# A two-layer hybrid decoder step: a third buffer for the sample states, and three products moved to ScalarE

**Profiler page.** One profiled execution on the slowest core, in us unless ns is written; L12 is line 12 of the kernel. 1 busy time (PEld: TensorE's weight loads), 2 busy tenths in 40 slices (PEclk: granted clock), 3 DMA queues, 4 the chain that ended last, 5 costly groups with the idle time before them and its releaser, 6 DMA issues.

```text
span 6481.8 us, 66171 instructions; the slowest of 8 cores (6456.3 to 6481.8 us)
## 1 busy us (share of the span) xinstructions
PE 3405.6 (53%) x18336; PEld 1599.5 (25%) x18662; DVE 2537.3 (39%) x4718; ACT 1901.8 (29%) x3718; POOL 1474.7 (23%) x1741
## 2 busy tenths in 40 slices
PE   1633146463213655277527853576357644774377
PEld 1311023231102322133213321232123321332133
DVE  1464322135432314722463236423642255325531
ACT  0333002133210213432343234413441244224421
POOL 0033431103343111411141113211321122212221
PEclk6856578785556878588758885788568766887587
DMA  8503466871245772033102320132013311231023
GB/s 149 133 14 103 141 156 154 166 157 33 70 137 157 160 176 85 1 111 130 63 10 98 133 88 20 65 112 103 33 53 110 117 59 40 92 130 59 27 94 115
DMA packets 123785, 624.27 MB, mean 96 GB/s; under 512 B 14561, under 2 KB 20593, under 8 KB 58882
## 3 DMA queue, kind: packets, MB, share of 16 engines
q0 software_dynamic: 56592, 411.20, 24.2%
q1 hardware_dynamic: 66834, 208.83, 9.2%
HBM read 589.29 MB, written 153.24 MB: 115 GB/s over the span
## 4 chain that ended last, share of the span: by engine, by line
PE 34%; DVE 22%; DMA 14%; ACT 12%; issue 12%; POOL 3%; DVEq 1%; SPq 1%; ACTq 0%; POOLq 0%
PE psum L459 33%; DVE arena L513 14%; ACT arena L493 8%; DMA arena<-sssd 5%; DVE arena L519 5%; DMA arena<-wstr 3%; POOL arena L513 3%; ACT L493 2%; ACT arena L526 2%; DMA arena<-wada 1%; PE psum L463 1%; DMA wcache<-arena 1%; DVE arena L528 1%; DVEq L134 1%; DVE arena L676 1%
## 5 line engine op out<-in xcount | busy, mean ns | idle before, releaser
L459 PE MATMUL psum<-arena 128*128 128x512 bf16 (+9 forms) x17270 | 3279.0, 342 | 2570.0 <-DVE arena L513 879.9
L459 PEld LDWEIGHTS psum<-arena 128*128 128x128 bf16 (+1 forms) x17596 | 1496.1, 108 | 4305.5 <-issue 3164.9
L513 POOL TENSOR_TENSOR arena<-arena 128x512 f32<-128x512 f32 (+4 forms) x1120 | 1202.8, 1091 | 1985.3 <-DVE arena L513 808.7
L493 ACT ACTIVATE arena<-arena 128x512 bf16<-128x512 f32 (+8 forms) x925 | 550.1, 621 | 1966.3 <-PE psum L459 680.1
L513 DVE TENSOR_TENSOR arena<-arena 128x512 bf16<-128x512 bf16 (+8 forms) x1267 | 785.8, 635 | 849.2 <-ACT arena L493 609.4
L513 DVE TENSOR_TENSOR arena<-psum,arena 128x512 bf16<-128x512 f32 (+6 forms) x1244 | 653.7, 529 | 1008.7 <-PE psum L459 955.1
L493 ACT ACTIVATE arena<-psum,arena 128x128 bf16<-128x128 f32 (+3 forms) x1378 | 602.1, 439 | 950.4 <-PE psum L459 843.4
L519 DVE SCALAR_TENSOR_TENSOR arena<-arena 128x512 f32<-128x512 f32 (+2 forms) x778 | 568.9, 731 | 749.3 <-ACT arena L493 513.3
L493 ACT ACTIVATE arena<-psum 128x512 f32<-128x512 f32 (+5 forms) x536 | 272.0, 527 | 815.5 <-PE psum L459 615.0
L534 POOL DMA_DIRECT2D arena<-wcache x276 | 149.0, 540 | 1279.9 <-PE psum L459 1270.2
L463 PE MATMUL psum<-arena 128*128 128x128 bf16 (+4 forms) x1066 | 158.0, 286 | 502.3 <-DVE arena L528 249.7
(11 more groups left out here) (21 smaller groups left out, 177.6 us busy)
## 6 DMA issues: line engine op xcount, KB each, us to landing
arena<-wcache POOLq DMA_DIRECT2D x276, 1024.0 KB, 5.3
arena<-wstr POOLq DMA_DIRECT2D x92, 1024.0 KB, 15.1
wcache<-arena SPq DMA_DIRECT2D x92, 1024.0 KB, 11.0
arena<-sssd SPq DMA_DIRECT2D x128, 256.0 KB, 2.7
ssds<-arena SPq DMA_DIRECT2D x128, 256.0 KB, 2.0
arena<-wada POOLq DMA_DIRECT2D x24, 1024.0 KB, 22.3
scrST<-arena SPq DMA_DIRECT2D x10, 1024.0 KB, 3.9
arena<-xp SPq DMA_DIRECT2D x16, 512.0 KB, 4.2
```

Source lines behind the costliest of these rows:

```text
L459: e.matmul(o, lhsT=l, rhs=r, start=s, stop=t, skip_group_check=True),
L493: p.add("act", lambda e, o=out.ap, i=in_.ap, f=func, kw=kw: e.activation(out=o, in_=i, func=f, **kw), reads=reads, writes=writes)
L513: e.tensor_tensor(out=o, in0=i, in1=j, op=f), reads=reads, writes=writes)
```

**Old kernel.**

- time, two runs: 6484.25 and 6699.79 us (median 6592.02)
- profiled execution: 6483.42 us; span of its slowest core 6481.8 us
- busy share of the span: PE 53%, DVE 39%, ACT 29%, POOL 23%
- granted TensorE clock: 0.729 on that core
- chain that ended last, by engine: PE 34%, DVE 22%, DMA 14%, ACT 12%, issue 12%, POOL 3%
- state loads on that chain: DMA arena<-sssd 5%

**Task.**

```python
# prompt, per chunk of 128 tokens and head (ssd_scan)
acum   = cumsum(dt * a)
lmat   = exp(where(causal, acum[l] - acum[s], -inf))       # decay between two tokens
y_diag = einsum('lsn.., lsh, shp', C·B, lmat, x*dt)
y_off  = C @ h_prev * exp(acum);   h = h * exp(acum[-1]) + states
# sample, one token: state h is (32 heads, 64, 128) per sample and layer, read and written back
h_new = h * exp(dt * a) + (x * dt) ⊗ B
y     = sum(h_new * C, over the 128 states)
# both
y = (y + d_skip * x) * silu(z);   y = rms_norm(y) * ssd_norm_w
```

**Change tried.** The state loads get a third buffer, and a load is issued two pieces ahead, before the store of the piece at hand. In each piece the product x·dt ⊗ B, one GpSimd operation on 128x512, becomes four ScalarE copies of 128x128, each with a scale per partition. In `prep`, the product of the triangle with dt·a, also one GpSimd operation, becomes four ScalarE copies too. In `chunk_end_b`, the scaled evacuation of a PSUM bank, one VectorE operation on 128x512, becomes four ScalarE copies of 128x128. Two KB of SBUF go from the persistent region to the samples' region.

```diff
-    bufA = [s2([PP, 128], F32) for _ in range(2)]
+    bufA = [s2([PP, 128], F32) for _ in range(3)]
...
-                DMA("sp", A.ap.rearrange("p a n -> p (a n)"), sssd_d[l][:, hi, lo:hi_], f"sa{q}", writes=A.all().keys)
-                xcol = V(xdt_q.ap[:, hi * HP + pp * PP: hi * HP + pp * PP + PP], xdt_q.all().keys)
-                TT("pool", Bf.all(), xdt_q.all(), B_q.all(), ALU.mult, in0_ap=bc_last(xcol, NST), in1_ap=bc_mid(B_q.all(), PP))
-                STT("dve", A.all(), A.all(), dtq.v((4 + hi, 5 + hi)), Bf.all(), ALU.mult, ALU.add)
-                DMA("sp", ssds_d[l][:, hi, lo:hi_], A.ap.rearrange("p a n -> p (a n)"), f"so{q}", reads=A.all().keys)
-                TT("pool", Bf.all(), A.all(), C_q.all(), ALU.mult, in1_ap=bc_mid(C_q.all(), PP))
...
+        def load(n):
+            hi, pp, lo, hi_ = rng(n)
+            A = bufA[n % 3]
+            DMA("sp", A.ap.rearrange("p a n -> p (a n)"), sssd_d[l][:, hi, lo:hi_], f"sa{n % 3}", writes=A.all().keys)
+
+        load(0)
+        load(1)
+        for n in range(len(pieces)):
+            hi, pp, lo, hi_ = rng(n)
+            if n + 2 < len(pieces):
+                load(n + 2)
+            A = bufA[n % 3]
+            Bf = bufB[n % 2]
+            c0 = hi * HP + pp * PP
+            for i4 in range(PP):
+                ACT(Bf.v(i4, None), B_q.all(), AF.Copy, scale=V(xdt_q.ap[:, c0 + i4:c0 + i4 + 1], xdt_q.all().keys))
+            STT("dve", A.all(), A.all(), dtq.v((4 + hi, 5 + hi)), Bf.all(), ALU.mult, ALU.add)
+            DMA("sp", ssds_d[l][:, hi, lo:hi_], A.ap.rearrange("p a n -> p (a n)"), f"so{n % 3}", reads=A.all().keys)
+            TT("pool", Bf.all(), A.all(), C_q.all(), ALU.mult, in1_ap=bc_mid(C_q.all(), PP))
...
-            TT("pool", Rg[par].all(), triu, daall.v(c, None), ALU.mult, in0_ap=bc_mid(triu, 4),
-               in1_ap=bc_last(V(daall.ap[:, c, h0:h0 + 4], daall.v(c, None).keys), 128))
+            for e4 in range(4):
+                ACT(Rg[par].v(e4, None), triub, AF.Copy,
+                    scale=V(daall.ap[:, c, h0 + e4:h0 + e4 + 1], daall.v(c, None).keys))
...
-                TT("dve", yznT.v((4 * q4, 4 * q4 + 4), tok), PS(7), pcol.v(l, (NORMW + 4 * q4, NORMW + 4 * q4 + 4)), ALU.mult,
-                   in0_ap=PSA[:, 7, :].rearrange("p (a b) -> p a b", a=4),
-                   in1_ap=bc_last(pcol.v(l, (NORMW + 4 * q4, NORMW + 4 * q4 + 4)), 128))
+                for kk in range(4):
+                    kc = 4 * q4 + kk
+                    ACT(yznT.v(kc, tok), PS(7, kk * 128, kk * 128 + 128), AF.Copy,
+                        scale=pcol.v(l, (NORMW + kc, NORMW + kc + 1)))
```

More of the change, by code:

```diff
@@ L293, in build_program @@
     E = st.enter_context
-    P_BYTES = 92 * 1024
+    P_BYTES = 90 * 1024
     DYN_BYTES = 98 * 1024
-    SMP_BYTES = 16 * 1024
+    SMP_BYTES = 18 * 1024
     ARENA = P_BYTES + DYN_BYTES + SMP_BYTES
@@ L439, in build_program @@
                   + [f"i{i}" for i in range(12)]
-                  + ["sq0", "sq1", "sq2", "sq3", "sq4", "sq5", "sa0", "sa1", "so0", "so1", "sg0", "sg1", "sg2", "ss0", "ss1", "scv", "sd2d", "svs"])
+                  + ["sq0", "sq1", "sq2", "sq3", "sq4", "sq5", "sa0", "sa1", "sa2", "so0", "so1", "so2", "sg0", "sg1", "sg2", "ss0", "ss1", "scv", "sd2d", "svs"])
     dsems = {n: E(nc.semaphore("d_" + n)) for n in dsem_names}
@@ L794, in smp_ssd @@
            out_ap=xdt_q.ap.rearrange("p (i c) -> p i c", i=4))
[L795 to L803, removed]
-                DMA("sp", A.ap.rearrange("p a n -> p (a n)"), sssd_d[l][:, hi, lo:hi_], f"sa{q}", writes=A.all().keys)
-                xcol = V(xdt_q.ap[:, hi * HP + pp * PP: hi * HP + pp * PP + PP], xdt_q.all().keys)
-                TT("pool", Bf.all(), xdt_q.all(), B_q.all(), ALU.mult, in0_ap=bc_last(xcol, NST), in1_ap=bc_mid(B_q.all(), PP))
-                STT("dve", A.all(), A.all(), dtq.v((4 + hi, 5 + hi)), Bf.all(), ALU.mult, ALU.add)
-                DMA("sp", ssds_d[l][:, hi, lo:hi_], A.ap.rearrange("p a n -> p (a n)"), f"so{q}", reads=A.all().keys)
-                TT("pool", Bf.all(), A.all(), C_q.all(), ALU.mult, in1_ap=bc_mid(C_q.all(), PP))
-                p.add("dve", lambda e, o=y_q.ap[:, hi * HP + pp * PP: hi * HP + pp * PP + PP], i=Bf.ap:
-                      e.tensor_reduce(out=o, in_=i, axis=AX.X, op=ALU.add), reads=Bf.all().keys, writes=y_q.all().keys)
-                yield
@@ new lines, in smp_ssd, with rng @@
+        pieces = [(hi, pp) for hi in range(4) for pp in range(HP // PP)]
+        def rng(n):
+            hi, pp = pieces[n]
+            lo = (pp * PP) * NST
+            return hi, pp, lo, lo + PP * NST
+        def load(n):
[16 more added lines that the diff above has]
+            TT("pool", Bf.all(), A.all(), C_q.all(), ALU.mult, in1_ap=bc_mid(C_q.all(), PP))
+            p.add("dve", lambda e, o=y_q.ap[:, c0:c0 + PP], i=Bf.ap:
+                  e.tensor_reduce(out=o, in_=i, axis=AX.X, op=ALU.add), reads=Bf.all().keys, writes=y_q.all().keys)
+            yield
```

**Effect.** The kernel now needs 2.9% more time.

The changed kernel takes 6702.6 us (median): 1.029 times the time before, 95% interval 1.024 to 1.034. The profiled execution took 6694.6 us. In some executions of any of these kernels some cores get a lower clock and the time is longer: the ratios are of executions without it (6484 to 6563 us for the kernel before), and where a profiled one had it, its rows are of a core that kept its clock.

The account below looks back on a forecast made before the run. It took sample pieces to be bound by VectorE's loop once the load wait goes, and the mixer by ScalarE's order: 6484 - 100 + 240 = about 6625 us; predicted 6620, 6480 to 6750 in 8 of 10.

Parts of the forecast that it names:

- the mixer's loss: Mixer: copies moved onto ScalarE lengthen each chunk by 7.5 us, over 32 chunks 240 us lost.
- the samples' gain: Sample pieces: wait for the state load goes, 4.2 to about 3.1 us per piece; at most 135 us, counted as 100.
- the mixer's 7.5 us per chunk: Mixer: loss per chunk from ScalarE's added copies in items and at the chunk's end, with VectorE somewhat relieved.
- The slower evacuations: Mixer, chunk's end: four evacuations in one bank go from every 1.53 us to 2.6, 4 us more per chunk.
- Plain items: Mixer items: ScalarE's copies, matmul, exponentials and casts in order take 4.2 to 4.8 us, against VectorE's 4.15 or so.
- VectorE somewhat relieved: Mixer: relief of VectorE, allowed for in taking the loss as 7.5 us per chunk; no separate size given.
- The way to the other side: Mixer: VectorE's loop shortens without GpSimd's products, only 2 us lost per chunk, time about 6440 us; no separate chance given.
- the part that it wrote off: Sample pieces: some of the at most 135 us is lost as copies hold up ScalarE's evacuations, leaving 100.

**Why the prediction had the direction and not the sizes.**

The forecast was a loss, 6620 us, 2.1% over the profiled 6483 us before; measured were 6702.6 us, 1.029 times before. The direction was argued rightly: in the mixer, work moved to ScalarE costs more than the sample pieces save. Both terms of the sum were too kind to the change: the mixer's loss was put at 240 us and was 275, the samples' gain at 100 and was 68. Together that is 67 of the 71 us by which the span's growth (211 us) went past the forecast's sum (140).

- **The main cause, measured.** The eight mixers went from 181.4 to 215.8 us each, 275 us. With only the triangle products on ScalarE a mixer takes 208.4 us, with only the evacuation there 175.8, with neither 181.0. So the products cost 27.4 us per mixer, 219 us in all. The evacuation by itself gains about 5 us per mixer (of the 42 us over eight mixers, the core's span shows 18), and costs 7.4 when it comes on top of the products.
- **Why the products cost so much.** On GpSimd they were made beside the other engines and, at a chunk's end, 6 us before the exponentials that need them began. On ScalarE they stand in series with the rest: four copies 1.67 us, 0.83 us of waiting for the matmul that reads them, four exponentials 1.75 us, for each item. With the same copies issued one item earlier the 0.83 us vanished in plain items, ScalarE was as busy as in the changed kernel (136 us of a mixer against 139), and each mixer took 196.3 instead of 215.8 us. That is 156 us of the 275 by order alone. What remains above 181 us, 15 us per mixer, stays open; ScalarE's added work and the evacuation's place are both in it, and the earlier copies were not run with the evacuation back on VectorE.
- **The step that failed: what makes up the mixer's 7.5 us per chunk, 240 us in all.** Measured were 8.6 (34.4 over four chunks), but the sum came this near by luck, as errors in its parts cancelled. The slower evacuations were charged 4 us per chunk, and 1.5 more for the copies behind them, which left some 2 us for the triangle products in the items. Measured, the products alone cost 6.9 us per chunk (27.4 over four) and the evacuations alone save 1.3. The forecast had the evacuations' pace right (2.6 us) but did not count who else was at work: before, they stood behind VectorE's work on two items; on ScalarE they run beside it. Plain items were priced at 4.2 to 4.8 us against 4.15, which is about what came (two items 8.9 to 9.3 against 8.3 us). The two steps at a chunk's change, 2.4 and 2.5 us longer, were left out: there ScalarE has squares, table loads and an exponential to do, and the products now stand among them.
- **"VectorE somewhat relieved" bought nothing.** VectorE's busy time in a mixer did fall, from 127 to 97 us, more than the 11 us (16 evacuations of 0.69) that were moved; with the products alone moved it was 106. Without GpSimd's products beside it a pair of its small operations took 0.95 us instead of 1.61. But VectorE then waited for ScalarE, up to 9.2 us at a time. The way to the other side that the forecast named, a shorter VectorE loop, was real and did not set the time.
- **The samples' 100 us were 68, and for another reason than the one given.** The forecast took the piece to fall from 4.2 to 3.1 us. Apart from the first pieces of each stretch it fell to 3.7: the third buffer was to take away the wait for the load, but a load now waits until the store before it has landed (3.2 us), and the next store stands behind that load in the queue, so that loads again come only just ahead of their updates. With the store issued first the piece took 2.99 us, the span was 62 us shorter, and the sample stretches were 130 us below those of before. The forecast had blamed ScalarE's copies for the part that it wrote off; that run leaves next to nothing for them.
- **Which engine was the busy one.** The Trainium skill, "Perfetto Trace Analysis", section "Optimizing Scalar/DVE Operations", says that offloading some work to ScalarE may make sense if VectorE is saturated. The runs here do not follow that line: VectorE was busy 127 of 182 us in the mixer, so not saturated, and yet the move off VectorE alone gained 5 us per mixer. What lost was work moved off GpSimd, which was busy 73 of 182.

**What to carry to other kernels.**

Before work moves to another engine, ask where it will stand in that engine's order: work that a lightly loaded engine did ahead of time becomes part of the chain when it is put in front of what the chain waits for, even if the new engine is far from full. The same slow operation can gain where it then runs beside the bottleneck and cost where it runs behind it, so price a move by what waits for its end, not by its duration alone. With one more buffer, follow the queue too: a load that waits for an old store should not stand ahead of the next store.

**What the runs showed of the hardware.**

- Four ScalarE copies of 128x128 bf16 with a scale per partition took 1.67 us, while one cast of 128x512 without a scale took 0.61; four from PSUM took 1.75, where VectorE evacuated the same bank in 0.69.
- A pair of VectorE operations with both inputs in SBUF (128x256 f32) took 1.61 us beside GpSimd's products and 0.95 without them. The Trainium skill, "SBUF — State Buffer", section "Who interferes with whom", says that a VectorE instruction with two SBUF inputs contends with a GpSimd instruction that reads SBUF; the rows agree.
- A store of 256 KB landed in 2.0 us before (median, the next load issued behind it), in 3.2 with a load of the same size issued just ahead of it, and in 2.2 with three buffers and the load issued behind it.
